# Stick-breaking attention: scores of the next piece moved between the q and the k projection

**Profiler page.** How to read it: one execution, slowest core, us unless ns; L and a number is a source line. 1 busy time by engine, 2 the same in 40 slices (tenths; PEclk the granted TensorE clock), 3 DMA queues, 4 the chain that set the end, 5 groups by cost and what they waited for, 6 DMA issues and landing times.

```text
span 1339.8 us, 14629 instructions
## 1 busy us (share of the span) xinstructions
PE 1250.0 (93%) x5935; PEld 997.7 (74%) x5935; DVE 450.7 (34%) x773; ACT 420.7 (31%) x588; POOL 558.8 (42%) x287
## 2 busy tenths in 40 slices
PE   4888888799999999999999899989899999999997
PEld 3766555587888888888878677666788888888886
DVE  4795665326111111100060476774611111110005
ACT  4133233433322232211232554442332322222121
POOL 5292563045544444444454322211454444444442
PEclk8898898799999999999999999989899999999999
DMA  7341121332333333333323211111143333323311
GB/s 205 95 134 41 49 72 37 126 121 82 107 94 99 103 98 94 95 96 99 104 78 112 79 49 63 48 47 32 48 144 103 100 94 94 95 95 106 99 63 63
DMA packets 159602, 119.39 MB, mean 89 GB/s; under 512 B 24832, under 2 KB 145192, under 8 KB 159536
## 3 DMA queue, kind: packets, MB, share of 16 engines
q1 hardware_dynamic: 159536, 118.46, 29.7%
HBM read 113.04 MB, written 4.21 MB: 88 GB/s over the span
## 4 chain that ended last, share of the span: by engine, by line
PE 81%; DVE 11%; ACT 2%; POOL 2%; issue 2%; DMA 1%; SPq 1%; DVEq 0%; ACTq 0%
PE ps L1256 15%; PE ps L1257 15%; PE ps L1258 15%; PE ps L1278 8%; PE ps L1279 8%; PE ps L1280 8%; DVE sg L875 3%; POOL wlo L496 1%; PE ps L1616 1%; PE ps L1593 1%; PE ps L1457 1%; PE ps L1437 1%; PE ps L1604 1%; POOL h L566 1%; PE ps L1285 1%
## 5 line engine op out<-in xcount | busy, mean ns | idle before, releaser
L496 POOL TENSOR_TENSOR wlo<-raw,whi 128x1024 fp32r<-128x1024 f32 x190 | 457.3, 2411 | 666.9 <-ACT whi L591 666.3
L1256 PE MATMUL ps<-xhi,whi 128*128 128x512 f32 (+1 forms) x992 | 384.4, 387 | 18.4 <-POOL wlo L496 9.7
L1257 PE MATMUL ps<-xlo,whi 128*128 128x512 f32 (+1 forms) x992 | 377.4, 380 | 0.0
L1258 PE MATMUL ps<-xhi,wlo 128*128 128x512 f32 (+1 forms) x992 | 377.2, 380 | 0.0
L591 ACT CAST whi<-raw 128x1024 fp32r<-128x1024 f32 x190 | 197.5, 1046 | 233.4 <-PE ps L1280 182.3
L1256 PEld LDWEIGHTS ps<-xhi,whi 128*128 128x128 f32 x992 | 190.2, 192 | 61.0 <-DVE oqk_lo L1205 9.1
L1258 PEld LDWEIGHTS ps<-xhi,wlo 128*128 128x128 f32 x992 | 190.0, 192 | 34.8
L1257 PEld LDWEIGHTS ps<-xlo,whi 128*128 128x128 f32 x992 | 190.3, 192 | 32.4
L875 DVE TENSOR_TENSOR gt<-ps,sg 128x512 f32<-128x512 f32 x44 | 30.4, 692 | 372.7 <-PE ps L1258 372.7
L1278 PE MATMUL ps<-whi,ghi 128*128 128x512 f32 x352 | 137.1, 389 | 0.0
L1280 PE MATMUL ps<-whi,glo 128*128 128x512 f32 x352 | 136.9, 389 | 0.0
(11 more groups left out here) (200 smaller groups left out, 1210.7 us busy)
## 6 DMA issues: line engine op xcount, KB each, us to landing
raw<-in_ffn_w SPq DMA_DIRECT2D x132, 512.0 KB, 3.7
raw<-in_odd_w_in SPq DMA_DIRECT2D x24, 512.0 KB, 3.7
raw<-in_even_w_in SPq DMA_DIRECT2D x16, 512.0 KB, 4.6
h<-in_x SPq DMA_DIRECT2D x8, 512.0 KB, 5.6
raw<-in_even_w_out SPq DMA_DIRECT2D x8, 512.0 KB, 3.7
raw<-in_odd_w_out SPq DMA_DIRECT2D x8, 512.0 KB, 3.5
bias<-rel_scratch SPq DMA_DIRECT2D x8, 256.0 KB, 4.1
out<-h SPq DMA_DIRECT2D x4, 512.0 KB, 2.6
```

Source lines behind the costliest of these rows:

```text
L496: eng.tensor_tensor(wlo[:, b % WS, :], raw[:, b % RAW, :], whi[:, b % WS, :].bitcast(F32), ALU.subtract).then_inc(w_lo, 1)
L1256: eng.matmul(o_, w_hi_, x_hi_, start=start, stop=False)
L1257: eng.matmul(o_, w_hi_, x_lo_, start=False, stop=False)
L1258: return eng.matmul(o_, w_lo_, x_hi_, start=False, stop=stop)
```

**Starting point.**

| what | value |
|---|---|
| time, median of 3 | 1335.86 us |
| the profiled execution's own time / its span | 1341.55 us / 1339.8 us |
| TensorE busy in the whole span | 1250.0 us (93%) |
| share of the chain that ended last: TensorE / VectorE / ScalarE | 81% / 11% / 2% |
| stretch from 745 to 910 us (stick-breaking): TensorE / VectorE / ScalarE busy | 151.34 / 115.33 / 78.44 us of 165 |
| granted TensorE clock in that stretch | 0.98 of full speed |

**Reference program.**

```python
qc, kc, vc = jnp.split(h @ odd_w_in[o], 3, axis=-1)
mix = stick_breaking_attention(qc, kc, vc) @ odd_w_out[o]
# inside, for each block of 128 queries against all keys up to its end:
z = jnp.einsum('bhqd,bhkd->bhqk', qb, kp).astype(jnp.float32) * scale
log_keep = jnp.where(strict, jax.nn.log_sigmoid(-z), 0.0)
rev = lax.cumsum(log_keep, axis=3, reverse=True)
after = jnp.concatenate([rev[..., 1:], jnp.zeros_like(rev[..., :1])], axis=-1)
w = jnp.where(strict, jnp.exp(jax.nn.log_sigmoid(z) + after), 0.0)
outs.append(jnp.einsum('bhqk,bhkd->bhqd', w.astype(vp.dtype), vp))
```

**Modification.** In a tick with `n % 3 == 0` that has two runs of projections, TensorE issues the scores of piece `n + 1` after q's last groups and the transposes and ahead of k's first groups; until now they stood at the tick's head. There are seven such ticks (n = 0, 3, ..., 18). The programs of the other engines stay as they are.

```diff
             for n in range(-1, PIECES + 1):
-                if n + 1 < PIECES:
+                runs = oqk_runs(n)
+                between = n % 3 == 0 and len(runs) == 2
+                if n + 1 < PIECES and not between:
                     stick_scores(n + 1)
-                runs = oqk_runs(n)
                 early = EARLY_AT.get(n, ())
                 if runs:
                     oqk(*runs[0])
@@
                 if 0 <= n - 1 < PIECES:
                     stick_turn(n - 1)
+                if between:
+                    stick_scores(n + 1)
                 if runs[1:]:
                     oqk(*runs[1])
```

**Forecast.** TensorE was taken to set the stage's pace, busy 151 of 165 us, so waits add directly. Seven waits growing from 1.04 to 3.4 us add 16.7 us, giving 1352.5 us, range 1347.5 to 1357.5.

**After the run.** Run time went up by 1.9%.

The changed kernel takes 1362.24 us (median of 4 runs, 1358.51 to 1362.73), the kernel before 1336.22 us in 4 runs (1334.35 to 1337.63). The ratio is 1.0192 with a 95% interval of 1.0172 to 1.0211: slower, by 26.0 us.

A forecast was written before the change was run, and what follows sets the result against it.

The forecast's parts named there:

- The direction: Whole kernel: slower by over 0.2% at a chance of 0.94, within 0.2% at 0.02, faster by over 0.2% at 0.04.
- work in order on ScalarE: ScalarE runs keep and beta of the moved scores before q's high part, so q's copy stands behind gates awaiting late scores.
- The wait was forecast at 3.4 us: TensorE before k's first matmul: 0.12 to keep's start, 1.94 gates, 0.63 high part and handover, 0.69 low part, 0.05 to TensorE.
- No later tick waited for the late scans: Later gates delay the piece's scans, but TensorE is held up by as much, so no second wait was expected there.
- nothing would win the wait back: In the stage on TensorE: nothing was expected to regain the added 16.7 us of waiting.
- 24.0 - 7.3 = 16.7 us more: Seven waits before k's first matmul: 3.4 us each, 24.0 in all, replace 1.04 us each, 7.3 in all.

**Why the prediction was wrong.**

**The main cause.** The kernel became 26.0 us slower (1336.22 to 1362.24 us) because TensorE now stands idle for 3.25 us, instead of about 1, ahead of seven k projections, and behind six of these waits runs at half clock for 3.4 us or more. Of the 23.8 us that the stick-breaking stage lost, 14.05 went with the longer waits and 9.75 with the clock. Moving the scores behind q's groups moved them behind the moment at which ScalarE needs them: its program does the gates of those scores before it copies q out of the shared bank, so the copy, and k behind it, waited for the scores, two gates, the copy and the low part in a row. The waits grew from 7.3 to 22.8 us. With ScalarE's copy alone put ahead of the gates, TensorE's order unchanged, the wait fell to 0.86 us or less and the kernel took 1329.97 us, less than before the change.

**What was right.** The direction, and the reason: work in order on ScalarE, not the amount of work on TensorE. The wait was forecast at 3.4 us and measured at 3.25; the sum for all seven at 16.7 us more and measured at 15.5. No later tick waited for the late scans, as forecast. That nothing would win the wait back was nearly so: in the new order the matmuls of a pair kept TensorE busy for 0.19 us less (18.80 against 18.99), so the waits cost the stage 14.05 us and not 15.5.

**The step that failed.** The prediction summed up the wait as "24.0 - 7.3 = 16.7 us more" and took that for the whole. It counted idle time on TensorE only by its length and left out what TensorE does behind it. Behind six of the seven waits the granted clock was at its lower level, near 0.5, five times for some 3.4 us of matmuls and about twice as long behind the first. The short falls cost 1.5 us each: a pair of heads took 23.5 us and more with the fall and 22.05 in the one case without. With unread matmuls put into the wait, and k held up as long as with the wait empty, the clock stayed at 1.00 through all seven ticks, the stage took 167.45 instead of 177.2 us, and the kernel took 1350.42 us, 11.8 us less than with the wait empty and inside the range that the prediction gave. The time lies 4.7 us above that range, and the missing term is 9.75 us.

**It could have been read beforehand.** The kernel before has one idle stretch of nearly this length, further down in the same stage, and its timeline shows what followed:

```profile
896.25 0.79 PE L1632 MATMUL ps<-whi,xhi 128*128 128x512 f32 x1 [2.98 <-DVE xlo L875]
...
897.70 0.63 PE L1632 MATMUL ps<-whi,xhi 128*128 128x512 f32 x1
...
903.33 0.39 PE L1632 MATMUL ps<-whi,xhi 128*128 128x512 f32 x1
```

Its windows there (columns: the window, its length, busy time and count of TensorE, its weight loads, VectorE, ScalarE and GpSimd, then the granted clock, DMA share, GB/s) give the clock behind it:

```profile
894.00:898.00 4.00, 1.75 (x4) 1.46 (x5) 4.00 (x6) 4.00 (x7) 0.00 (x0) 0.67 0.00 0
898.00:902.00 4.00, 4.00 (x12) 3.02 (x12) 1.90 (x3) 0.04 (x1) 0.00 (x0) 0.50 0.00 0
902.00:905.50 3.50, 3.43 (x17) 2.40 (x15) 1.16 (x2) 0.00 (x0) 0.00 (x0) 0.97 0.00 0
```

After 2.98 us without work the matmuls took 0.63 us, twelve of them and about 0.43 us apart, until about 902 us. Behind the old waits of about 1 us the clock stayed at 1.00. A forecast that made waits three times as long had a row that showed this. An estimate by it: twelve matmuls at 0.43 instead of 0.23 us are 2.4 us more, and in each of seven ticks they would have given 1369 us (1352.5 + 7 x 2.4). That is too much, since one wait had no fall behind it and most falls were shorter than this one, but it names the missing term. The 1.5 us of a short fall could be read only after the change.

**What stays open.** Of the 26.0 us between the medians 2.2 are not in the stage's 23.8 and were not located; the part of the program ahead of the stage alone differed by more than that from one profiled execution to the next (745.18 to 752.75 us). Why one of the seven waits had no fall behind it, and why the first had one twice as long, was not tried. Nor was why the kernel with q's copy put first on ScalarE gained 6.8 us on the kernel before (1336.78 to 1329.97): its profile shows 3.75 in the stage and 3.0 behind it, and about 4 us of that is less time at the lower clock behind waits that were the same in both kernels.

**What to carry to other kernels.**

Moving work on one in-order engine moves the moment at which every other engine gets to its own queue's next item: follow each consumer's program from the moved piece on, and move its order along, or what stands behind the moved piece waits for it. Where TensorE is the pace-maker, price a longer wait by its length plus what the clock does behind it, and take that from an idle stretch of like length in the same trace. If such a wait can't be removed, it can be filled: unread matmuls gave back 9.75 of the 23.8 us lost in the stage here.

**What the runs showed of the hardware.**

Of the 23.8 us lost in the stage 9.75 went with the clock, not the wait (177.2 us with the wait empty, 167.45 with it filled): idle stretches of 3.25 us were followed by the lower level in six of seven cases, one of 2.98 us in the kernel before as well, those of 0.97 to 1.41 us ahead of the k projections there were not. How long the clock stayed low varied: about 3.4 us behind five of the six, twice that behind the sixth and behind the 2.98 us, and again 3.4 us behind the like stretch of 2.99 us in the kernel with q's copy put first.

VectorE's scans were held up while GpSimd split weights. In the kernel before, a scan that started just behind a split took 2.99 us and ended 0.8 us after it, and the next of its shape, with GpSimd idle, took 0.93:

```profile
820.26 2.40 POOL L496 TENSOR_TENSOR wlo<-raw,whi 128x1024 fp32r<-128x1024 f32 x1 [9.65 <-ACT whi L591]
820.48 2.99 DVE L1185 TENSOR_TENSOR_SCAN wq<-keep,newest 128x384 f32<-128x384 f32 x1
...
823.71 0.93 DVE L1185 TENSOR_TENSOR_SCAN wq<-keep,newest 128x384 f32<-128x384 f32 x1
```

Four scans, two of 384 columns and two shorter ones, took 4.47 us beside this one split, 6.74 beside two in the second pair, and 8.86 beside three in the kernel in which q's copy on ScalarE and q's low part on VectorE were both put first. The splits took longer too, 2.86 us each there (8.58 for three) against a mean of 2.41 in the kernel before. By the Trainium skill, "Trainium Architecture — The Big Picture", section "What this means for kernel authors", the two engines share a port pair and exclude each other on it. The runs agree, in that the scan above ends after the split by little less than the 0.93 us that it takes alone; that the port is the cause was not tried by itself.
